# A hybrid decoder step on eight cores: attention beside the value projection

**Profile.** One profiled execution on the slowest core, in us unless ns is written; L12 is line 12 of the kernel. 1 busy time (PEld: TensorE's weight loads), 2 busy tenths in 40 slices (PEclk: granted clock), 3 DMA queues, 4 the chain that ended last, 5 costly groups with the idle time before them and its releaser, 6 DMA issues.

```text
span 926.7 us, 8233 instructions; the slowest of 8 cores (876.3 to 926.7 us)
## 1 busy us (share of the span) xinstructions
PE 716.1 (77%) x3295; PEld 277.8 (30%) x3295; DVE 170.5 (18%) x238; ACT 183.0 (20%) x318; POOL 128.5 (14%) x137
## 2 busy tenths in 40 slices
PE   3999999999999855767877766676676776666664
PEld 2566666565555422322211111111111111111110
DVE  4824414311112133421101000000000000000000
ACT  4615214212211334533112000000000000000000
POOL 4720000000004255734410000000000000000000
PEclk9999999999999978976999999999999999999999
DMA  8986667687667897996999999999999999999994
GB/s 237 319 277 176 181 177 193 190 240 209 182 185 226 238 322 237 321 298 190 315 336 325 331 327 318 335 323 334 319 335 322 332 321 337 322 330 328 333 314 171
DMA packets 71055, 257.29 MB, mean 278 GB/s; under 512 B 8233, under 2 KB 8361, under 8 KB 70880
## 3 DMA queue, kind: packets, MB, share of 16 engines
q1 hardware_dynamic: 66000, 239.19, 82.2%
q0 software_dynamic: 5008, 17.49, 6.0%
HBM read 255.52 MB, written 1.17 MB: 277 GB/s over the span
## 4 chain that ended last, share of the span: by engine, by line
DMA 53%; PE 31%; issue 5%; POOL 4%; DVE 3%; ACT 2%; SPq 1%; POOLq 0%; DVEq 0%; ACTq 0%
DMA few_raw<-weights 47%; PE ps L504 17%; PE ps L563 8%; DMA few_kc<-cache_k,few_index_k 4%; PE ps L560 3%; DMA few_x_raw<-xT 2%; PE ps L531 1%; POOL few_vc L1401 1%; POOL few_kc L1401 1%; PE ps L642 1%; DMA few_psc<-pool_scale 1%; DVE few_w_lo L1052 1%; SPq L470 1%; POOL few_z L1419 1%; POOL few_ga L1445 1%
## 5 line engine op out<-in xcount | busy, mean ns | idle before, releaser
L563 PE MATMUL ps<-few_raw,few_h_x 128*64 128x512 f32 x704 | 192.2, 627 | 87.1 <-DMA few_raw<-weights 86.2
L563 PE MATMUL ps<-few_raw,few_act_x 128*64 128x512 f32 x352 | 94.9, 618 | 45.5 <-DMA few_raw<-weights 45.1
L504 PE MATMUL ps<-few_w_hi,few_xb_hi 128*128 128x512 f32 x256 | 106.9, 418 | 15.1 <-DVE few_w_lo L1052 15.0
L563 PEld LDWEIGHTS ps<-few_raw,few_h_x 128*64 128x64 f32 x704 | 35.6, 136 | 235.1 <-DMA few_raw<-weights 233.4
L504 PE MATMUL ps<-few_w_hi,few_xb_lo 128*128 128x512 f32 x256 | 101.8, 398 | 0.0
L504 PE MATMUL ps<-few_w_lo,few_xb_hi 128*128 128x512 f32 x256 | 101.7, 397 | 0.0
L563 PE MATMUL ps<-few_raw,few_xq 128*64 128x512 f32 x320 | 83.5, 632 | 0.0
L1052 DVE TENSOR_TENSOR few_w_lo<-few_raw,few_w_hi 128x1024 fp32r<-128x1024 f32 x32 | 41.4, 1292 | 136.9 <-ACT few_w_hi L753 136.9
L504 PEld LDWEIGHTS ps<-few_w_hi,few_xb_hi 128*128 128x128 f32 x256 | 48.7, 190 | 44.5 <-DVE few_w_lo L1052 19.3
L563 PEld LDWEIGHTS ps<-few_raw,few_act_x 128*64 128x64 f32 x352 | 17.4, 134 | 122.3 <-DMA few_raw<-weights 122.3
L753 ACT CAST few_w_hi<-few_raw 128x1024 fp32r<-128x1024 f32 x32 | 33.4, 1043 | 96.8 <-PE ps L531 92.0
(11 more groups left out here) (155 smaller groups left out, 554.8 us busy)
## 6 DMA issues: line engine op xcount, KB each, us to landing
few_raw<-weights SPq DMA_DIRECT2D x444, 512.0 KB, 18.6
few_x_raw<-xT SPq DMA_DIRECT2D x8, 516.0 KB, 15.0
few_psc<-pool_scale SPq DMA_DIRECT2D x1, 512.0 KB, 5.5
few_x_own<-x_own SPq DMA_DIRECT2D x1, 512.0 KB, 7.4
y<-few_y SPq DMA_DIRECT2D x4, 128.0 KB, 13.7
few_const<-const SPq DMA_DIRECT2D x1, 462.5 KB, 13.4
few_kc<-cache_k,few_index_k POOLq DMA_INDIRECT x16
few_vc<-cache_v,few_index_v POOLq DMA_INDIRECT x16
```

Of the source, the lines that this page charges most:

```text
L504: mm = nc.tensor.matmul(out, x, w[part(n)][:, k, :], start=start and i == 0, stop=stop and i == 2)
L563: mm = nc.tensor.matmul(bank(i)[k * s.ROWS:(k + 1) * s.ROWS, :], operand(i)[:, at, 0:s.ROWS], raw(n)[:, k, :], start=j == 0, stop=kt >= BL ...
```

**Starting point.**

| of the kernel before | |
|---|---|
| median of 3 runs | 927.79 us (925.74 to 955.74) |
| the profiled execution's own time | 928.89 us |
| its span, core 7 (slowest) / core 0 (fastest) | 926.7 us / 876.3 us |
| spans of cores 1 to 6 | 894.7, 913.4, 920.4, 923.9, 925.1, 924.5 us |
| core 7, busy: PE, DVE, ACT, POOL | 716.1, 170.5, 183.0, 128.5 us |
| core 7, DMA: bytes, mean rate | 257.29 MB, 278 GB/s |
| core 7, last key/value weight product begins | 313.2 us |
| core 7, last wait for a chunk ends / span ends | 917.0 us / 926.7 us |
| core 7, own chunks beside key/value work (`few_xq`, 128x64): 320 matmuls | 83.5 us busy, 4 matmuls a chunk, 1.04 us a chunk |
| core 7, granted TensorE clock in the five stretches of 25 us from 325 to 450 us | 0.73, 0.86, 0.93, 0.66, 0.80 |
| core 0, busy: PE, DVE, ACT | 744.4, 626.5, 565.7 us |

**Computes.**

```python
h = rms_norm(x, norm_g) @ w_in                 # 2048 -> [q | k | v | u | g_attn | g_pool]
q, k = rms_norm(q, q_g), rms_norm(k, k_g)      # 16 heads of 64
# stick-breaking attention, strictly causal; the samples also read 2048 cached keys and values each, by pages of 128
z = einsum('bthd,bshd->bhts', q, k) * HEAD_DIM ** -0.5 + sb_bias
log_keep = where(causal, log_sigmoid(-z), 0.0)
after = cumsum(log_keep, axis=3, reverse=True) - log_keep
a = exp(where(causal, log_sigmoid(z) + after, -inf))
o_attn = einsum('bhts,bshd->bthd', a, v)
# pooling branch: trailing window means (2, 4, 8, 16) of u minus u, one linear map for each group
o_pool = einsum('btgc,gce->btge', p, w_pool) * pool_scale
mixed = sigmoid(g_attn) * (o_attn @ w_attn_proj) + sigmoid(g_pool) * o_pool
h = x + mixed @ w_out
gate, up = split(rms_norm(h, norm2_g) @ w_gate_up)
y = h + (silu(gate) * up) @ w_down
```

**Patch.** The 44 places after the key/value stage go. Own chunks beside key/value chunks are 2, 4 and then 3, 3, 2 in turn, 88 in all instead of 80, and attention units are placed among the value blocks, one every 2.4 places (few) or 3.2 (many). The unit's chain has one bank of scores in PSUM in place of two, and one group of two pages is held in place of two groups; cache pages have memory of their own and are fetched from early on. The prompt's weights are held, and their products with the values are made in two halves, as each value block is complete. During this stage the blocks of own chunks have one PSUM bank in place of two. GpSimd's parts of the running sums, the window means and the gated merge go to VectorE; GpSimd keeps the fetches and stores. On few cores the ring has 6 buffers from the start in place of 11, then 7 more after the key/value stage and 12 more after attention, 25 in all.

```diff
 KV_STREAM = [(KV, i, j) for i in range(KV_BLOCKS) for j in range(KV_CHUNKS)]
 OWN_STREAM = [(OWN_B, i, j) for i in range(BLOCKS) for j in range(BLOCK_TILES[i] // KC)]
-BESIDE = [2] * (2 * KV_CHUNKS) + [3] * (2 * KV_CHUNKS)
-PAUSED = 44
+BESIDE = [2] * KV_CHUNKS + [4] * KV_CHUNKS + [3, 3, 2] * 5 + [0]
 STREAM = [c for n, chunk in enumerate(KV_STREAM) for c in [chunk] + OWN_STREAM[sum(BESIDE[:n]):sum(BESIDE[:n + 1])]]
-SPREAD = OWN_STREAM[sum(BESIDE):OWN_STREAM.index((OWN_B, B_ATTN, 0))]
-for place in range(PAUSED):
-    due = SPREAD[place * len(SPREAD) // PAUSED:(place + 1) * len(SPREAD) // PAUSED]
-    STREAM += due or [(REST, 0, 0)]
-STREAM += OWN_STREAM[OWN_STREAM.index((OWN_B, B_ATTN, 0)):]
+STREAM += OWN_STREAM[sum(BESIDE):]
...
+GP = 2
 PROMPT, NEW, CACHE = "prompt", "new", "cache"
 GROUPS = NPAGE // GP
-TURN_W, APPLY = 6, 8
-AT_FIRST = KV_LAST[-1] + 2
+BIAS, SIZE, SUM, WEIGH, TURN_W, APPLY = 1, 2, 3, 4, 5, 7
+AT_FIRST = KV_LAST[1] + 11
+APPLY_HALF = [KV_LAST[2] + 4, KV_LAST[3] + 3]
+APPLY_NEW, TURN_S = KV_LAST[3] + 4, KV_LAST[3] + 8
+GATE_AT = KV_LAST[3] + 9
+POOLED_AT = U_TURN_AFTER[1] + 3
...
+LATE_X, LATE_PAGES, LATE_KV = 3, 5, 7
...
-        s.AT_ORDER = [u for i, one in enumerate(sample) for u in prompt[ceil(i * share):ceil((i + 1) * share)] + [one]]
+        share = len(prompt) / GROUPS
+        s.AT_ORDER = sample[:1] + [u for i, one in enumerate(sample[1:])
+                                   for u in prompt[ceil(i * share):ceil((i + 1) * share)] + [one]]
...
-        extra = 2 * s.PARTS if s.HALVES else 0
-        s.SLOTS = s.RAW + extra
-        holds = {slot: -1 for slot in range(s.RAW)} | {slot: KV_LAST[-1] for slot in range(s.RAW, s.SLOTS)}
+        s.AFTER_KV = 2 * s.PARTS + LATE_X if s.HALVES else 0
+        s.AFTER_AT = LATE_PAGES + LATE_KV if s.HALVES else 0
+        s.SLOTS = s.RAW + s.AFTER_KV + s.AFTER_AT
+        holds = {slot: -1 if slot < s.RAW else KV_LAST[-1] if slot < s.RAW + s.AFTER_KV else s.AT_FREE
+                 for slot in range(s.SLOTS)}
...
-ROLES = [Role("few", MANY, FEW, TOKENS, True, 2, 11, 2, 5), Role("many", 0, MANY, P, False, 2.5, 5, 4, 3)]
+ROLES = [Role("few", MANY, FEW, TOKENS, True, 2.4, 1, 6, 2, 5), Role("many", 0, MANY, P, False, 3.2, 1, 5, 4, 3)]
...
-        O_BANK, S_BANK, Z_BANK, W_BANK, OWN_BANK, TURN_BANK = 0, 1, 2, 4, 5, 7
+        S_BANK, OWN_BANK, Z_BANK, TURN_BANK, T_BANK = 4, 5, 6, 7, 2
+        KV_COLS = slice(0, 2 * P)
+        Z, W = ps[:, Z_BANK, :], ps[:, TURN_BANK, :]
+        O = ps[:, Z_BANK, :]
+        S, S_NEW = ps[:, Z_BANK, 0:2 * P], ps[:, S_BANK, 0:2 * P]
+        BANK_OF = [i - B_POOL if B_POOL <= i < B_ATTN else
+                   OWN_BANK + (i % 2 if FIRST[i] < KV_LAST[1] or i >= B_ATTN else 0) for i in range(BLOCKS)]
+        BANK_BEFORE = [BANK_OF[:i].count(BANK_OF[i]) for i in range(BLOCKS)]
...
                 def score(u):
                     kind, part = s.AT_ORDER[u]
-                    width = s.u_width(u)
-                    if u >= 2:
-                        pe.wait_ge(biased, u - 1)
+                    z = Z[0:s.u_rows(u), 0:s.u_width(u)]
+                    if u == 0:
+                        pe.wait_ge(n_placed, s.UNITS)
+                        pe.wait_ge(*in_place(max(i for i in range(B_POOL) if BANK_OF[i] == Z_BANK)))
                     else:
-                        pe.wait_ge(kv_kept, s.NB * KV_BLOCKS)
-                    pe.wait_ge(n_placed, s.UNITS)
+                        pe.wait_ge(biased, u)
+                    if applied_by(s.SCORE_AFTER[u]):
+                        pe.wait_ge(s_summed, applied_by(s.SCORE_AFTER[u]))
+                    if s.SCORE_AFTER[u] >= s.APPLY_HALF[0]:
+                        pe.wait_ge(o_kept, 1)
...
                 def turn_weights(u):
                     pe.wait_ge(weighted, u + 1)
                     if u:
                         pe.wait_ge(w_kept, u)
-                    else:
-                        pe.wait_ge(s_kept, 2 * KV_BLOCKS)
-                    w = mem.w[u % 2]
+                    if u_turns_by(s.SCORE_AFTER[u] + TURN_W):
+                        pe.wait_ge(u_placed, u_turns_by(s.SCORE_AFTER[u] + TURN_W))
+                    w = z_of(u)
                     if s.kind_of(u) == NEW:
-                        tr = nc.tensor.transpose(ps[0:NT, W_BANK, 0:P], w[:, 0:NT], mem.ident())
+                        tr = nc.tensor.transpose(W[0:NT, 0:P], w, mem.ident())
                     else:
                         rows = s.u_rows(u)
                         for b in range(s.u_width(u) // P):
-                            tr = nc.tensor.transpose(ps[:, W_BANK, b * P:b * P + rows], w[0:rows, b * P:(b + 1) * P],
-                                                     mem.ident(rows))
+                            tr = nc.tensor.transpose(W[:, b * P:b * P + rows], w[:, b * P:(b + 1) * P], mem.ident(rows))
...
+                def apply_half(half):
+                    last = s.AT[PROMPT, (half + 1) * s.HALF_PARTS - 1]
+                    pe.wait_ge(w_kept, last + 1)
+                    pe.wait_ge(kv_kept, s.NB * (3 + half))
+                    pe.wait_ge(biased, scores_by(s.APPLY_HALF[half]))
+                    pe.wait_ge(s_summed, applied_by(s.APPLY_HALF[half]))
+                    for here in range(s.HALF_PARTS):
+                        part = half * s.HALF_PARTS + here
+                        w = mem.hold[part]
...
+                def apply_cache(u):
+                    part = s.AT_ORDER[u][1]
+                    pe.wait_ge(w_kept, u + 1)
+                    pe.wait_ge(biased, scores_by(s.APPLY_CACHE[part]))
+                    if part:
+                        pe.wait_ge(s_summed, part)
+                    if s.APPLY_CACHE[part] > s.APPLY_HALF[0]:
+                        pe.wait_ge(o_kept, 1)
+                    for here in v_page[places(part)]:
+                        pe.wait_ge(here, 16 * (part // s.HELD + 1))
+                    for b in range(GP):
+                        values = mem.vc[:, part % s.HELD * GP + b, :].rearrange("p (i c) -> p i c", i=2)
                         for j in range(4):
                             at = j * 32
-                            w = mem.wT[0:NT, at:at + 32] if kind == NEW else mem.wT[:, b * P + at:b * P + at + 32]
-                            mm = nc.tensor.matmul(ps[at:at + 32, S_BANK, 0:2 * P], w, values[:, :, j * P:(j + 1) * P],
-                                                  start=kind == NEW, stop=kind == CACHE and part == GROUPS - 1 and b == GP - 1)
-                    mm.then_inc(applied, 1)
+                            mm = nc.tensor.matmul(S[at:at + 32, :], mem.wT_s[:, b * P + at:b * P + at + 32],
+                                                  values[:, :, j * P:(j + 1) * P], start=b == 0, stop=b == GP - 1)
+                    mm.then_inc(s_applied, 1)
...
                 def weigh(u):
-                    width = s.u_width(u)
-                    act.wait_ge(*decayed(u))
-                    if u >= 2:
-                        act.wait_ge(w_turned, u - 1)
-                    rows = s.u_rows(u)
-                    nc.scalar.activation(mem.w[u % 2][0:rows, 0:width], mem.z[u % 2][0:rows, 0:width], ACT.Exp).then_inc(weighted, 1)
+                    act.wait_ge(decayed, u + 1)
+                    nc.scalar.activation(z_of(u), z_of(u), ACT.Exp).then_inc(weighted, 1)
...
+                def merge(j):
+                    i, cols = B_ATTN + j, slice(j * COL, (j + 1) * COL)
+                    dve.wait_ge(*in_place(i))
+                    nc.vector.tensor_tensor(mem.ga[:, cols], kept_at(i), mem.ga[:, cols], ALU.mult).then_inc(attn_gated, 1)
+                    dve.wait_ge(attn_gated, j + 1)
+                    dve.wait_ge(pool_gated, j + 1)
+                    nc.vector.tensor_tensor(mem.mp[:, cols], mem.ga[:, cols], mem.mp[:, cols], ALU.add).then_inc(mixed_made, 1)
...
+                    kind, width, sums = s.kind_of(u), s.u_width(u), sums_of(u)
+                    z, soft, of_sample = z_of(u), mem.soft[0:s.u_rows(u), 0:width], sum(not of_prompt(v) for v in range(u))
+                    dve.wait_ge(biased, u + 1)
+                    if u:
+                        dve.wait_ge(decayed, u)
+                    if kind == CACHE:
+                        dve.wait_ge(carried, of_sample)
+                    nc.vector.tensor_scalar(sums, z, 0.0, None, ALU.max).then_inc(floored, 1)
+                    dve.wait_ge(floored, u + 1)
                     dve.wait_ge(soft_made, u + 1)
                     if kind == PROMPT and not s.HALVES:
                         for h in range(4):
                             keys = slice(h * P, (h + 1) * P)
-                            op = nc.vector.tensor_tensor_scan(sums[0:s.QW, keys], sums[0:s.QW, keys], mem.soft[0:s.QW, keys],
-                                                              0.0, ALU.add, ALU.add)
-                        op.then_inc(summed, 1)
-                        return
```

(133 more changed lines are left out.)

433 lines of the change are left out of this document (216 added, 217 removed).

**Predicted.** TensorE was to bound the key/value stage, 313 + 38 + 8 + 15 = 374 us, then the weight stream the rest, 509 + 3 + 10 us: about 896 us. Predicted 895 us, range 874 to 922.

**After the run.** New time over old: 1.0192, so slower.

The changed kernel takes 944.41 us (median of 5 runs, 942.74 to 952.81) against 927.79 us (5 runs, 924.94 to 955.74): a ratio of 1.0192, with a 95% interval of 1.0167 to 1.0217. The ratio leaves out slow runs, in which cores of one die showed a lower clock than the rest, as in that of 952.81 us. The changed kernel is slower, by about 2%; whether by more than 2% the interval leaves open.

The account below looks back on a forecast made before the run.

Parts of the forecast that it names:

- the forecast's end of the key/value stage: First stage on a slow core, set by TensorE: 313 + 38 + 8 + 15 = 374 us.
- 15 us for TensorE waits on a single score bank and for block changes in a single bank: Key/value stage: allowance of 15 us added to TensorE's path for waits on single PSUM banks.
- fewer chunks landed at the stage's end (6): End of key/value stage: 6 weight chunks already landed, taken off the 324 left, so 318 remain to stream.
- The work moved: Key/value stage: attention adds some 38 us of TensorE time at full clock, eight more weight chunks about 8 us.
- The second part: After the key/value stage: weight stream sets the pace, 318 chunks x 1.60 = 509 us, plus rows and tail.
- 509 + 3 + 10 = 522 us: After the key/value stage: 509 us weight chunks, 3 us scale and input rows, 10 us tail.
- The 34 us that the forecast put on this loss: Kernel before, from 313 us to last chunk: 569 us of transfer in 603 us; most of the loss should go.
- The other side that was named, page fetches: Key/value stage: late page groups stall TensorE 80 us in place of 15, about 957 us; slower by over 2%: 0.11.
- the 15.9 us that the forecast took: Page fetches: landing time seen in the kernel before; if repeated, TensorE may stand 10 us for each of eight groups.

**Why the prediction was wrong.**

The direction was wrong: 895 us were forecast, with a chance of 0.75 for a gain of over 2%, and 944.41 us were measured against 927.79 us before. The step that failed is in the forecast's end of the key/value stage, 374 us; it came at 413 us on the slowest core, core 4.

**Main cause of the slower time.** The change cut the ring of landing buffers on cores 1 to 7 from 11 to 6 for the key/value stage, and left the split of a chunk's weights, made by ScalarE and VectorE, 5 places ahead of the chunk's use (the lead). ScalarE works in order: an exponential that was ready to run at 345.6 us ran at 353.3 us, behind a split whose chunk landed at 350.9 us. With 6 buffers the split it comes to next is that of a chunk whose buffer was given back only one place ago, so it stood 121 us in the stage from 150 us on, and the norm and attention steps behind it came late; TensorE, which also works in order, stood for them (3.9 us in that place). Shortening the lead to 3 places, and nothing else, took the kernel from 1.0192 to 0.987 of the time before, with the stage ending at 380 us in place of 413. Giving the ring 8 buffers at the old lead (with the cached values not fetched) took it from 1.0137 to 0.9799 against a control with 6, with the stage ending 25 us earlier. Each of the two edits turns the slower kernel into one faster than before.

This accounts for some 30 of the 49 us between forecast and measurement (1.0192 less 0.987 of 927.79 us). At 0.987 the kernel would take 916 us in the session of the forecast, still 21 us above it. In the profile of the kernel with the lead of 3 the slowest core's stage ended at 383 us, 9 us late, and 524 us lay behind it, where 522 were forecast; the rest, which includes 10 us by which the kernel before itself differs between the two sessions, stays open.

**The step that failed: "15 us for TensorE waits on a single score bank and for block changes in a single bank".** Waits cost 37 us more than before (41.4 of idle time against 4.2), and with the gaps the granted clock fell in stretches, for which the forecast had no term and which cost an estimated 14 to 20 us more than before (16 or 21, by two ways of counting, against 2 or 1). Together that is 51 to 57 us in place of 15. With the lead of 3 the same two came to about 20 us (17 and 3 to 4). The cause named was wrong as well: of TensorE's 35 us of idle time from 150 us on, the waits of the transpositions for ScalarE's exponential (14.3 us) and for norm steps (11.7 us) were 26, and behind them stood the landing of weights; in front of the score matmuls, prompt and cache, there were 1.8 us, and no wait for a block's bank shows. The forecast took the smaller ring into account only as fewer chunks landed at the stage's end (6), not as a limit on how early a chunk can be asked for. That the ring shrank to 6 buffers and the split stayed 5 ahead could be read in the diff.

**The work moved: right.** 38 us of attention at full clock and 8 us of extra chunks were forecast, 46 us. The stage's growth of 98 us less 37 of idle time and 14 to 20 of clock leaves 41 to 47 us; with the lead of 3, 65 less 17 less 3 to 4 leaves 44 to 45 us.

**The second part: right to 8 us.** 509 + 3 + 10 = 522 us were forecast behind the stage, and 530 us measured on core 4 (609 us before); with the lead of 3 it was 520 us on that core, in a session in which the kernel before took 917.32 us and not 927.79. The loss there did go: from the stage's end to 500 us the core's DMA moved 317 GB/s, against 291 in the kernel before, and from 500 to 900 us 328 against 329. Whether the landing buffers added late, VectorE's merges or the absence of page fetches did it was not tested. The 34 us that the forecast put on this loss were too many: it reckoned with 186 MB from 313 us to the last chunk, and core 7's DMA moved 189.7 MB from 313 to 917 us, which at 327 GB/s leaves 24 us; the sum does not use them. Of the 47 us that the sum missed on core 4 (374 + 522 against 413 + 530), 39 lie in the stage.

**The other side that was named, page fetches: wrong.** Ten microseconds for each of eight groups were feared. The key pages landed in 7.3 us (median of all fetches); the 15.9 us that the forecast took were the longest of three such landings in its chain, the others 9.0 and 9.2. The score matmuls on cached keys had 0.6 us of idle time in front of them. Leaving out half of the pages gained about half a per cent by the medians, within the intervals, though the stage ended 13 us earlier than in the changed kernel's profile of another session, so what the pages' traffic costs stays open. TensorE did stand for something that landed late, by way of ScalarE, but it was the weights.

**What the clock took.** The granted clock stayed at 1.00 from 150 us on in the stage of the kernel before, where TensorE had no wait over 1 us, and fell to the lower of its two levels (1.2 GHz of 2.4) at times in the changed one, behind gaps of up to 6.8 us. After a gap of 6.2 us it was 0.50 from 260 to 270 us, and the 24 products of a chunk that began at 266.5 us took 7.33 us, 1.7 more than the 5.60 us of a chunk at full clock. With the shorter lead, and fewer gaps, the means were 0.97 and 0.98 (0.89 and 0.93 in the changed kernel). The Trainium skill, on the page "TensorE: Matmul & The Clock Gate", section "Terms", puts the penalty of throttled time at that time multiplied by the share of pulses withheld; the trace agrees: 3.5 us of that chunk at a clock of 0.50 make 1.7 us, as measured.

**What to carry to other kernels.**

When an in-order engine is asked for work a fixed number of places ahead, the ring must be deeper than that lead by as many places as a load takes to land; cutting the ring means cutting the lead with it. Here the stage had 120 places in 413 us, some 3.4 us each, and the loads that were waited for took 5 to 9 us: a ring one place deeper than the lead was too small, and with three places ScalarE's waits for chunks fell from 121 to 34.5 us (lead of 3), or from 105 to 23.5 us (8 buffers). A wait that does no harm while little else is queued behind it can set the pace when other work is put there: in the kernel before ScalarE stood 37 us in front of its splits from 150 to 315 us, and TensorE waited 1.0 us in all. So before moving work beside a busy stage, list for each in-order engine what stands in front of the new steps, and when that can be done; the busy share of the engine (ScalarE was under 35% busy in this stage) does not show it. The Trainium skill, "Perfetto Trace Analysis", section "Optimization Strategy", says that interleaving regimes with different limits may help, and that repeating gaps on an engine that should be saturated can mean too few buffers; both agree with these runs: with the lead shortened the interleaved kernel took 0.987 of the time, and with 8 buffers in place of 6 TensorE's idle time from 150 us to the stage's end fell from 27.9 to 14.9 us.

**What the runs showed of the hardware.**

A weight chunk of 512 KB, 1.6 us at the rate of the second part (329 GB/s), took some 5 us from the issue of its load to its landing in a stage where DMA was busy for 0.6 to 0.8 of the time. The medians on core 4: the changed kernel (215 to 370 us), the kernel before, without page fetches in this stage (215 to 315 us), and the kernel with the lead of 3 (215 to 370 us).

```profile
few_raw<-weights SPq DMA_DIRECT2D x35, 512.0 KB, 5.2
```

```profile
few_raw<-weights SPq DMA_DIRECT2D x38, 512.0 KB, 4.4
```

```profile
few_raw<-weights SPq DMA_DIRECT2D x41, 512.0 KB, 5.8
```

So the landing did not become much slower with attention in the stage, and it was slower still in the kernel that was faster; what decided was how early the load could be issued. The loads that something waited for were the longer ones: the chain of waits has 5.3 to 9.2 us, and one whose buffer TensorE released at 342.38 us landed 8.46 us later. A DMA share of 0.6 is therefore no promise that a chunk asked for late comes at once. Half of the pages gone brought ScalarE's stand down only from 120.8 to 104.7 us.
